# Value projection of an attention trunk kernel: last token-major columns as one set of 512 from two panels, and the fillings of the units spread anew

## The chip, the cores and the metric

One core of a Trainium2 chip runs the program. The metric is the device time of one execution in microseconds, as the median of several runs.

## What is computed

The reference is one layer of a decoder trunk for 512 tokens of width 1024, in float32. A normalised input is multiplied with one wide matrix, and the columns of the product feed three groups of heads:

```python
hn = _rmsnorm(h, g_pre_mix[l])
proj = hn @ w_in[l]
(nq, nkc, nvc, nks, nvs, nkw, nvw, ngate, dq, dk, dv, hq, hf, hi, hg) = jnp.split(proj, split_pts, axis=-1)
o_nsa = _nsa(nq, nkc, nvc, nks, nvs, nkw, nvw, ngate, cmp_pos[l], cmp_w1[l], cmp_w2[l], nsa_slopes)
o_dil = _dilated(dq, dk, dv, dil_slopes)
o_hg = _hgrn2(hq, hf, hi, hg, lower_bounds[l])
mix = jnp.concatenate([o_nsa, o_dil, o_hg], axis=-1) @ w_out[l]
h = h + _rmsnorm(mix, g_post_mix[l])
...
h = h + _rmsnorm(u @ w_down[l], g_post_mlp[l])
gate = jax.nn.sigmoid(_rmsnorm(h, g_ple[l]) @ w_ple_gate[l])
h = h + (p[l] @ w_ple_proj[l]) * gate
```

The change is about the columns `nvw` (128, values of the window attention) and `dv` (384, values of the dilated attention).

## The kernel before, in words

**Numbers in two parts.** Each float32 operand of a large product is split into a high part (`Whi`, `Xhi`, `Uhi`) and the rest (`Wlo`, `Xlo`, `Ulo`). ScalarE rounds into the high part (`hi`, L760), VectorE subtracts to get the low part (`lo`, L1163). A product is three products on TensorE, high by high, low by high, high by low: the helper `three` (L1741 to L1743).

**Panels.** The weights come from memory as panels of 128 x 2048, numbered g. SyncE loads panel g into `raw[:, g % 2]` as soon as panel g-2 has been split; the split parts have two places too, so `hi(g)` waits until TensorE is done with panel g-2 (`last_use`). Panels 0 to 13 are projected one after the other before the attention.

**Jobs.** A job is one bank of results. Of the last panels, 14 to 17, panel 14 holds 256 columns (`nvw` and a third of `dv`) and panel 15 the other 256 of `dv`, for all 1024 rows. There is one job for each of the two panels and each of the four tiles of 128 tokens: eight jobs "V", token-major, 128 tokens by 256 columns, summed over 8 steps k of 128 rows, three products of 256 columns for each. Panels 16 and 17 give three jobs "T" (columns by 512 tokens).

**Units.** These jobs are not done in one go. The attention runs in 24 units u (head group, kind of attention, tile i of queries in the order 3, 0, 2, 1; unit u sees i + 1 tiles of keys) and 4 units of the dilated attention. For a unit TensorE issues the scores (L1927, two groups of heads, k), then a piece of a job, here called the filling (`spread`, the table `fill_of`), then the transposes of unit u-2 (L2051), then a piece of the values (L2063, L2067). VectorE adds the distance table and finds the largest score (L1493), ScalarE takes the exponential with its sum (L933), VectorE normalises in the following unit (L1449, L1450), and ScalarE copies the transposed blocks out (L912; L908 for the dilated units). All jobs of the fillings share bank 7 (`FB`), so a job begins only when the last one has been evacuated: by ScalarE for V jobs (L948), by VectorE for T jobs (L1253). Units 0 to 7 hold one V job each, units 8 to 19 a quarter of a T job each.

**Other work in the units.** `SPLIT_AT` names the units in which a panel is split: 15 in unit 0, 16 in unit 5, 17 in unit 9, 18 (`G_PLE`) in unit 16; both `hi` and `lo` stand at the end of the unit in their engine's queue. Eight products of the per-layer input (`PRODUCTS_BY`) use bank 7 from unit 20 on, with copies by ScalarE (L919). The split of panel 19 (`G_OUT`) is issued by ScalarE ahead of unit 26's exponentials. The third to fifth value sets go from `VN` to their strided places by 16 small copies that SyncE issues.

**Order in a queue.** Each engine takes its instructions in the order in which they are written, and waits with all that is behind. On ScalarE the order in a unit is this:

```python
for u in range(NA + 2):
    ...
        act.wait_ge(s_ev, n + 1)
        nc.scalar.activation(sr, sr, ACT.Exp, bias=mneg[:, n:n + 1], scale=-1.0,
    ...
    for n in spread_ended(u):
        ...
        act.wait_ge(job_done, n + 1)
    ...
    if u >= 2:
        t_copy(u - 2)
    ...
    if u in SPLIT_AT:
        hi(SPLIT_AT[u])
```

## Time and profile before

| what | value |
|---|---|
| runs | 716.79, 717.08, 717.29 us |
| median | 717.08 us |
| profiled execution, its own time | 716.87 us |
| its span | 715.1 us |
| TensorE busy | 694.7 us, 97% |
| VectorE busy | 465.2 us, 65% |
| ScalarE busy | 359.8 us, 50% |
| chain that ended last | 83% TensorE, 8% VectorE, 5% ScalarE |

The times are of whole executions; the profile is of one of them, and all its stamps are microseconds from the start of its span. Busy time of TensorE is an upper bound, since its products are pipelined: one begins while the one before it still drains. So the time that a product costs is read from the distance between the starts of neighbours, not from its duration. A row with a bracket says how long the engine had no work before it, and what ended that.

### The profile page before, as it was taken

Reading aid. Unit: us, or ns where it says so; the run is one execution under the profiler, and the core shown is the slowest. Engines: PE = TensorE matmul, PEld = TensorE weight load, DVE = VectorE, ACT = ScalarE, POOL = GpSimd, SP = SyncE. Lnnn points to the kernel's source line nnn. Section 1 sums busy time; section 2 is a strip of 40 time slices with the busy share of each in tenths; the row PEclk is TensorE's granted clock in tenths of the full one; section 3 lists DMA queues with packets and bytes.
Section 4 is the critical chain, followed back from the end, with each engine's and each line's share of the span. In section 5 each row is a group of like instructions: output and inputs, shape, how many; then the busy total and the mean of one; then the engine's idle time right before and its main releaser. Section 6 shows DMA issues by size and latency. Waiting matters only on the chain.

```text
span 715.1 us, 10138 instructions
## 1 busy us (share of the span) xinstructions
PE 694.7 (97%) x4126; PEld 557.5 (78%) x4126; DVE 465.2 (65%) x680; ACT 359.8 (50%) x559; POOL 12.1 (2%) x21
## 2 busy tenths in 40 slices
PE   5999999999999999999999999999999999999997
PEld 4888888888655556887887888878887888888787
DVE  4589964465766654266369748695568758728844
ACT  6656542656556654338545444453436443256651
POOL 1100000000000000003000000000000000000000
PEclk9999999999999999999999999999999999999999
DMA  9914333330211003831203251134212223223103
GB/s 331 388 30 179 118 119 119 117 119 1 89 59 60 1 2 119 326 115 60 82 36 117 71 214 70 60 118 159 77 59 68 110 88 118 86 91 118 27 37 114
DMA packets 15215, 76.42 MB, mean 107 GB/s; under 512 B 1920, under 2 KB 4000, under 8 KB 7616
## 3 DMA queue, kind: packets, MB, share of 16 engines
q1 hardware_dynamic: 14768, 72.92, 28.4%
q0 software_dynamic: 256, 2.84, 1.0%
q8 instruction: 33, 0.54, 0.3%
q14 instruction: 14, 0.11, 0.0%
q10 hardware_dynamic: 144, 0.00, 0.0%
HBM read 72.61 MB, written 2.10 MB: 104 GB/s over the span
## 4 chain that ended last, share of the span: by engine, by line
PE 83%; DVE 8%; ACT 5%; issue 3%; DMA 1%; DVEq 0%; ACTq 0%
PE bank L1741 25%; PE bank L1743 24%; PE bank L1742 24%; PE bank L1927 2%; DVE Wlo L1163 2%; PE bank L2063 2%; PE bank L2051 2%; ACT Whi L760 1%; ACT arena L933 1%; DMA gpre_s<-gpre 1%; PE bank L1945 1%; PE bank L1855 1%; DVE arena L1375 1%; DVE arena L1709 1%; DVE arena L1253 1%
## 5 line engine op out<-in xcount | busy, mean ns | idle before, releaser
L1741 PE MATMUL bank<-Xhi,Whi 128*128 128x512 f32 (+1 forms) x480 | 188.5, 393 | 10.4 <-DVE Xlo L1286 8.5
L1742 PE MATMUL bank<-Xlo,Whi 128*128 128x512 f32 (+1 forms) x480 | 186.0, 388 | 0.0
L1743 PE MATMUL bank<-Xhi,Wlo 128*128 128x512 f32 (+1 forms) x480 | 186.0, 387 | 0.0
L1741 PEld LDWEIGHTS bank<-Xhi,Whi 128*128 128x128 f32 x480 | 90.7, 189 | 34.8 <-DVE Xlo L1286 8.5
L1741 PE MATMUL bank<-Whi,Uhi 128*128 128x512 f32 (+1 forms) x304 | 116.8, 384 | 0.5 <-DVE Wlo L1163 0.5
L1742 PE MATMUL bank<-Wlo,Uhi 128*128 128x512 f32 (+1 forms) x304 | 114.9, 378 | 0.0
L1743 PE MATMUL bank<-Whi,Ulo 128*128 128x512 f32 (+1 forms) x304 | 114.9, 378 | 0.0
L1743 PEld LDWEIGHTS bank<-Xhi,Wlo 128*128 128x128 f32 x480 | 90.6, 189 | 18.6
L1742 PEld LDWEIGHTS bank<-Xlo,Whi 128*128 128x128 f32 x480 | 90.8, 189 | 17.2
L1163 DVE TENSOR_TENSOR Wlo<-raw,Whi 128x2048 fp32r<-128x2048 f32 x28 | 64.1, 2289 | 42.8 <-ACT Whi L760 42.8
L760 ACT ACTIVATE Whi<-raw 128x2048 fp32r<-128x2048 f32 x28 | 53.6, 1913 | 58.4 <-PE bank L1743 50.8
L1172 DVE TENSOR_TENSOR Wlo<-arena,Whi 128x2048 fp32r<-128x2048 f32 x20 | 45.8, 2289 | 51.0 <-ACT Whi L768 51.0
L1741 PEld LDWEIGHTS bank<-Whi,Uhi 128*128 128x128 f32 (+1 forms) x304 | 57.0, 187 | 14.3 <-DVE Wlo L1172 2.4
L1743 PEld LDWEIGHTS bank<-Whi,Ulo 128*128 128x128 f32 (+1 forms) x304 | 57.0, 187 | 10.7
L1742 PEld LDWEIGHTS bank<-Wlo,Uhi 128*128 128x128 f32 (+1 forms) x304 | 57.0, 188 | 10.6 <-issue 0.2
L768 ACT ACTIVATE Whi<-arena 128x2048 fp32r<-128x2048 f32 x20 | 38.4, 1918 | 51.6 <-PE bank L1743 51.6
L1172 DVE TENSOR_TENSOR Wlo<-raw,Whi 128x2048 fp32r<-128x2048 f32 x15 | 34.3, 2288 | 29.4 <-ACT Whi L768 29.4
L768 ACT ACTIVATE Whi<-raw 128x2048 fp32r<-128x2048 f32 x15 | 28.8, 1917 | 42.2 <-PE bank L1743 39.2
L933 ACT ACTIVATE arena<-arena 128x512 f32<-128x512 f32 (+3 forms) x56 | 32.1, 575 | 33.0 <-DVE arena L1493 30.0
L1741 PE MATMUL bank<-Whi,Xhi 128*128 128x256 f32 (+2 forms) x120 | 39.5, 329 | 1.1 <-ACT arena L948 1.1
L1742 PE MATMUL bank<-Wlo,Xhi 128*128 128x256 f32 (+2 forms) x120 | 38.5, 321 | 0.0
L1743 PE MATMUL bank<-Whi,Xlo 128*128 128x256 f32 (+2 forms) x120 | 38.5, 321 | 0.0
(238 smaller groups left out, 856.8 us busy)
## 6 DMA issues: line engine op xcount, KB each, us to landing
raw<-wst SPq DMA_DIRECT2D x42, 1024.0 KB, 4.7
arena<-wst SPq DMA_DIRECT2D x16, 1024.0 KB, 4.8
arena<-ctab POOLq DMA_DIRECT2D x1, 2624.0 KB, 13.6
arena<-xt SPq DMA_DIRECT2D x4, 512.0 KB, 7.3
arena<-xn SPq DMA_DIRECT2D x4, 512.0 KB, 12.3
arena<-xn SPq DMA_DIRECT2D x1, 2048.0 KB, 8.0
out<-arena SPq DMA_DIRECT2D x7, 256.0 KB, 2.0
raw<-wst SPq DMA_DIRECT2D x2, 512.0 KB, 6.7
```

The costliest lines, as they stand in the source:

```text
L760: nc.scalar.activation(Whi[:, wsl(g), :], raw[:, g % 2, :], ACT.Copy).then_inc(hi_done, 1)
L768: nc.scalar.activation(Whi[:, (n + 1) % 2, :], source, ACT.Copy).then_inc(use_hi, 1)
L933: nc.scalar.activation(sr, sr, ACT.Exp, bias=mneg[:, n:n + 1], scale=-1.0, accum_out=den[:, n:n + 1]).then_inc(p_exp, 1)
L1163: nc.vector.tensor_tensor(Wlo[:, wsl(g), :], raw[:, g % 2, :], Whi[:, wsl(g), :].bitcast(fp32), ALU.subtract).then_inc(lo_done, 1)
L1172: V2.tensor_tensor(Wlo[:, (n + 1) % 2, :], use_ready(q, name)[1], Whi[:, (n + 1) % 2, :].bitcast(fp32), ALU.subtract).then_inc(use_lo, 1)
L1253: V2.scalar_tensor_tensor(out=dst, in0=bank[:, :], scalar=scale, in1=R, op0=ALU.mult, op1=ALU.mult).then_inc(row_evac, 1)
L1741: mm(out_ap, w[0], x[0], start=start, stop=False, **kw)
L1742: mm(out_ap, w[0], x[1], start=False, stop=False, **kw)
L1743: return mm(out_ap, w[1], x[0], start=False, stop=stop, **kw)
L1927: mm(PB[2 * (u % 2) + k][:, 0:(i + 1) * P], T[r, Q0 + g, i * P:(i + 1) * P], T[r, (KS, KW)[b], 0:(i + 1) * P], start=True, stop=True).then ...
L2051: last = nc.tensor.transpose(PB[TRB[k]][:, j * P:(j + 1) * P], SR[:, n % (SRD * NKV), j * P:(j + 1) * P], ident)
L2063: last = mm(PB[OB][k * HD:(k + 1) * HD, s * P:SEQ], V[:, (VS, VW)[b], s, k * HD:(k + 1) * HD], PT[:, grp % 2, k, s, s * P:SEQ], start=(b = ...
```

## The change

Panels 14 and 15 now hold the same 512 columns, panel 14 for rows 0 to 511 and panel 15 for rows 512 to 1023. Four V jobs take the place of eight: for each tile of tokens 8 steps of three products of 512 columns, steps 0 to 3 from panel 14, 4 to 7 from panel 15. An evacuation is two activations of 256 columns, as the two halves go to different places. The fillings of units 0 to 6 hold four steps, those of units 7 and 8 two; T jobs stand in units 9 to 20. Panel 16 is split in unit 7 instead of 5, panel 18 in unit 17 instead of 16; the products of the per-layer input stand in units 21 to 26 instead of 20 to 25; the split of panel 19 moves on ScalarE behind unit 26's exponentials and copies. SyncE issues the 16 small copies ahead of the load of panel 18 instead of behind it.

```diff
--- before.py
+++ after.py
@@ -396,14 +396,12 @@
         t_job(13, 1024, T[:, DQ0 + 2, :], -HD ** -0.5)
         BANK = (0, 1, 2, 3, 0, 1, 2, 3, 0, 1, 2, 3, 1, 2, 3, 0, 1, 2, 3, 1, 0, 2)
         for t in range(TT):
-            jobs.append((14, "V", 0, 256, t, V[:, VW:DV0 + 1, t, :], 1.0))
-        for t in range(TT):
-            jobs.append((15, "V", 0, 256, t, VN[:, t, :, :], 1.0))
+            jobs.append((14, "V", 0, 512, t, (V[:, VW:DV0 + 1, t, :], VN[:, t, :, :]), 1.0))
         for j in range(2):
             t_job(16, j * P, T[:, DK0 + j, :])
         t_job(G_PT, 0, T[:, DK0 + 2, :])
         panel_jobs = {g: [n for n, j in enumerate(jobs) if j[0] == g] for g in range(N_IN)}
-        SPREAD = panel_jobs[14] + panel_jobs[15] + panel_jobs[16] + panel_jobs[17]
+        SPREAD = panel_jobs[14] + panel_jobs[16] + panel_jobs[17]
         H_JOB = [n for n, j in enumerate(jobs) if j[1] == "H"]
         H_PANELS = range(6, 14)
         NARROW = (*H_PANELS, G_PT)
@@ -472,7 +470,7 @@
             if g == 7:
                 steps.append(("state_decay",))
         steps += [("cmp_turn_hidden",), ("nsa",)]
-        PAIRS = (3,)
+        PAIRS = (3, 14)
 
         def last_use(g):
 
@@ -484,12 +482,12 @@
                 return y_mm, 8
             if g < G_MLP:
                 c = g - G_OUT
-                return (half_done, 2 + c // 2) if c % 2 == 0 else (y_mm, 8 + 2 * c + 2)
+                return (half_done, 3 + c // 2) if c % 2 == 0 else (y_mm, 8 + 2 * c + 2)
             if g < G_GATE:
                 c = g - G_MLP
                 return ((dn_mm, 4), (dn_mm, 8), (f_mm, 8 * PAIRED + 6), (f_mm, 8 * PAIRED + 8))[c]
             c = g - G_GATE
-            return (half_done, 4 + c // 2) if c % 2 == 0 else (gt_mm, 2 * c + 2)
+            return (half_done, 5 + c // 2) if c % 2 == 0 else (gt_mm, 2 * c + 2)
 
         def level_pairs(lev):
 
@@ -504,12 +502,12 @@
         NU, N_ROWS = len(units), NKV * len(units)
         NA = NU + TT
         TRB, OB, FB = (4, 5), 6, 7
-        V_AT = {u: u for u in range(8)}
-        T_FROM = 8
+        V_STEPS = (4, 4, 4, 4, 4, 4, 4, 2, 2)
+        T_FROM = 9
         C_SCORES, C_TURN = 3, 11
-        SPLIT_AT = {0: 15, 5: 16, 9: 17, 16: G_PLE}
+        SPLIT_AT = {0: 15, 7: 16, 9: 17, 17: G_PLE}
         PRODUCTS = ((3, 0), (3, 1), (0, 0), (0, 1), (1, 0), (1, 1), (2, 0), (2, 1))
-        PRODUCTS_BY = [min(8, max(0, u - 19) + max(0, u - 23)) for u in range(NA + 2)]
+        PRODUCTS_BY = [min(8, max(0, u - 20) + max(0, u - 23)) for u in range(NA + 2)]
 
         def products_at(u):
 
@@ -519,8 +517,9 @@
 
             return units[u][2] if u < NU else u - NU
 
-        V_JOBS, T_JOBS = panel_jobs[14] + panel_jobs[15], panel_jobs[16] + panel_jobs[17]
-        fill_of = [[(V_JOBS[V_AT[u]], k) for k in range(KT)] if u in V_AT else [] for u in range(NU)]
+        V_JOBS, T_JOBS = panel_jobs[14], panel_jobs[16] + panel_jobs[17]
+        v_steps = [(n, k) for n in V_JOBS for k in range(KT)]
+        fill_of = [v_steps[sum(V_STEPS[:u]):sum(V_STEPS[:u + 1])] for u in range(NU)]
         for m, n in enumerate(T_JOBS):
             for q in range(4):
                 fill_of[T_FROM + 4 * m + q] = [(n, 2 * q), (n, 2 * q + 1)]
@@ -582,7 +581,7 @@
         def use_ended(n):
 
             if n < 0:
-                return ((half_done, 3), (y_mm, 16))[n + 2]
+                return ((half_done, 4), (y_mm, 16))[n + 2]
             q, name = uses[n]
             if name in PANEL:
                 return f_mm, 8 * q + 2 * int(name[1]) + 2
@@ -648,9 +647,9 @@
             sp.dma_start(masks[:, :, :], lmask).then_inc(mask_in, 16)
             for g in range(2, G_OUT + 4):
                 load_panel(g)
-                if g == G_PLE:
+                if g == G_PT:
                     for t in range(TT):
-                        sp.wait_ge(*evac_of(panel_jobs[15][t]))
+                        sp.wait_ge(*evac_of(panel_jobs[14][t]))
                         for r in range(DIL):
                             sp.dma_start(V[32 * t:32 * t + 32, DV0 + 1:DV0 + 3, r, :],
                                          VN[r:P:DIL, t, :, :]).then_inc(v_in, 16)
@@ -922,8 +921,6 @@
                         if u >= NU:
                             for n in products_at(u)[0:1]:
                                 product_copy(n)
-                        if u == NA - 2:
-                            hi(G_OUT)
                         if u < NA:
                             span = slice(0, (units[u][2] + 1) * P) if u < NU else slice(P if u == NU else 0, 512)
                             for k in range(NKV):
@@ -945,12 +942,17 @@
                                 continue
                             act.wait_ge(job_done, n + 1)
                             act.wait_ge(hgo_ev, 2)
-                            nc.scalar.activation(jobs[n][5], PB[FB][:, 0:256].rearrange("p (v e) -> p v e", v=2),
-                                                 ACT.Copy, scale=rs_h[:, jobs[n][4]:jobs[n][4] + 1]).then_inc(job_evac, 1)
+                            for part in range(2):
+                                ins = nc.scalar.activation(jobs[n][5][part], PB[FB][:, 256 * part:256 * part + 256]
+                                                           .rearrange("p (v e) -> p v e", v=2), ACT.Copy,
+                                                           scale=rs_h[:, jobs[n][4]:jobs[n][4] + 1])
+                            ins.then_inc(job_evac, 1)
                         if u >= 2:
                             t_copy(u - 2)
                         for n in products_at(u)[u >= NU:]:
                             product_copy(n)
+                        if u == NA - 2:
+                            hi(G_OUT)
                         if u == NA:
                             hi(G_OUT + 1)
                         if u == 3:
@@ -1986,6 +1988,8 @@
                             pe.wait_ge(rs_done, 1)
                         for n, k in fill_of[u]:
                             g, kind, c, _, t, _, _ = jobs[n]
+                            if kind == "V" and k % 4 == 0:
+                                pe.wait_ge(lo_done, g + 1 + k // 4)
                             if k == 0:
                                 pe.wait_ge(lo_done, g + 1)
                                 if n > SPREAD[0]:
@@ -1994,8 +1998,10 @@
                                 c += k * (P if g in NARROW else 256)
                                 last = three(PB[FB][:, :], W(g, c, c + P), X(k, slice(0, SEQ)), k == 0, k == KT - 1)
                             else:
-                                last = three(PB[FB][:, 0:256], X(k, slice(t * P, (t + 1) * P)),
-                                             W(g, k * 256, (k + 1) * 256), k == 0, k == KT - 1)
+                                last = three(PB[FB][:, :], X(k, slice(t * P, (t + 1) * P)),
+                                             W(g + k // 4, k % 4 * 512, k % 4 * 512 + 512), k == 0, k == KT - 1)
+                                if n == V_JOBS[-1] and k == 3:
+                                    last.then_inc(half_done, 1)
                             if k == KT - 1:
                                 last.then_inc(job_done, 1)
 
@@ -2302,8 +2308,7 @@
     rest = (q[0:2], [(C_KS, P)], q[2:4], q[4:6], [(C_KW, P)], [(C_DQ, P)], [(C_DQ + P, P)], [(C_DQ + 2 * P, P)])
     for m in range(8):
         quarter(6 + m, m // 4, m % 4, rest[m])
-    cols(14, [(C_VW, P), (C_DV, P)])
-    cols(15, [(C_DV + P, 256)])
+    pair(14, [(C_VW, P), (C_DV, 384)])
     cols(16, [(C_DK, 256)])
     out[G_PT, :, :1024] = w_in[:, C_DK + 256:C_DK + 384].reshape(KT, P, P).transpose(1, 0, 2).reshape(P, 1024)
     def mix_rows(k):
```

ScalarE, units 0 and 1, before. Named are the exponentials (L933), the evacuation of a V job (L948) and the high half of a split (L760):

```order
L933 ACTIVATE arena<-arena 128x512 x2
L948 ACTIVATE arena<-bank,st 128x2x128
L760 ACTIVATE Whi<-raw 128x2048
L933 ACTIVATE arena<-arena 128x128 x2
L948 ACTIVATE arena<-bank,st 128x2x128
```

The same place in the changed kernel, where these are L930, L946 and L759:

```order
L930 ACTIVATE arena<-arena 128x512 x2
L759 ACTIVATE Whi<-raw 128x2048
L930 ACTIVATE arena<-arena 128x128 x2
L946 ACTIVATE arena<-bank,st 128x2x128
L946 ACTIVATE arena<-bank,st 128x256
```

The split of panel 15 follows unit 0's exponentials directly; the first evacuation is behind unit 1's, and is two activations.

ScalarE, units 5 to 8, before (L912 are the copies of transposed blocks):

```order
L933 ACTIVATE arena<-arena 128x128 x2
L948 ACTIVATE arena<-bank,st 128x256
L912 ACTIVATE arena<-bank 128x2x128 x2
L760 ACTIVATE Whi<-raw 128x2048
L933 ACTIVATE arena<-arena 128x384 x2
L948 ACTIVATE arena<-bank,st 128x256
L912 ACTIVATE arena<-bank 128x4x128 x2
L933 ACTIVATE arena<-arena 128x256 x2
L948 ACTIVATE arena<-bank,st 128x256
L912 ACTIVATE arena<-bank 128x128 x2
L933 ACTIVATE arena<-arena 128x512 x2
```

Units 6 to 9 in the changed kernel (L911 are the copies):

```order
L930 ACTIVATE arena<-arena 128x384 x2
L911 ACTIVATE arena<-bank 128x4x128 x2
L930 ACTIVATE arena<-arena 128x256 x2
L911 ACTIVATE arena<-bank 128x128 x2
L759 ACTIVATE Whi<-raw 128x2048
L930 ACTIVATE arena<-arena 128x512 x2
L946 ACTIVATE arena<-bank,st 128x2x128
L946 ACTIVATE arena<-bank,st 128x256
L911 ACTIVATE arena<-bank 128x3x128 x2
L930 ACTIVATE arena<-arena 128x128 x2
L911 ACTIVATE arena<-bank 128x2x128 x2
L759 ACTIVATE Whi<-raw 128x2048
```

The split of panel 16 has moved from behind unit 5's work to behind unit 7's; behind it stand unit 8's exponentials, and behind those the evacuation of the last V job. The split of panel 17 stays where it was, at the end of unit 9.

## Rows read from the trace of the kernel before

**Rows 1.** The page, part 1: busy time, share and instructions of each engine

```profile
PE 694.7 (97%) x4126; PEld 557.5 (78%) x4126; DVE 465.2 (65%) x680; ACT 359.8 (50%) x559; POOL 12.1 (2%) x21
```

**Rows 2.** Timeline, TensorE, unit 4's filling: start us, us, engine, line, operation, count [idle <-releaser]

```profile
168.50 0.39 PE L1741 MATMUL bank<-Whi,Xhi 128*128 128x256 f32 x1
...
171.48 0.82 PE L2051 MATMUL bank<-ident_s,arena 128*128 128x128 f32 x6
```

**Rows 3.** Timeline, TensorE, 512-column products before the attention stage, same columns

```profile
141.03 0.39 PE L1742 MATMUL bank<-Xlo,Whi 128*128 128x512 f32 x1
...
146.02 0.39 PE L1743 MATMUL bank<-Xhi,Wlo 128*128 128x512 f32 x1
```

**Rows 4.** Timeline, ScalarE and TensorE, units 0 to 2

```profile
149.85 0.19 ACT L933 ACTIVATION_READ_ACCUMULATOR arena<-arena 128x1 f32 x1
...
152.55 0.39 PE L1741 MATMUL bank<-Whi,Xhi 128*128 128x256 f32 x1
...
155.62 0.92 PE L1927 MATMUL bank<-arena 64*128 64x384 f32 x4
...
157.03 0.36 PE L1741 MATMUL bank<-Whi,Xhi 128*128 128x256 f32 x1 [0.49 <-ACT arena L948]
```

**Rows 5.** Timeline, VectorE, ScalarE and TensorE, units 5 to 7

```profile
178.67 2.29 DVE L1163 TENSOR_TENSOR Wlo<-raw,Whi 128x2048 fp32r<-128x2048 f32 x1 [4.11 <-ACT Whi L760]
...
180.88 0.55 DVE L1493 CUSTOM_DVE_ANT_0 arena<-arena,bank 128x384 f32<-128x384 f32 x1
...
182.69 0.46 ACT L948 ACTIVATE arena<-bank,st 128x256 f32<-128x256 f32 x1
...
183.29 0.36 PE L1741 MATMUL bank<-Whi,Xhi 128*128 128x256 f32 x1 [0.65 <-ACT arena L948]
```

**Rows 6.** Timeline, TensorE, VectorE and ScalarE, units 7 to 9

```profile
186.24 0.38 PE L2051 MATMUL bank<-ident_s,arena 128*128 128x128 f32 x2
...
188.50 0.69 DVE L1493 CUSTOM_DVE_ANT_0 arena<-arena,bank 128x512 f32<-128x512 f32 x1 [0.98 <-PE bank L1927]
...
190.66 0.84 ACT L912 ACTIVATE arena<-bank 128x384 f32<-128x384 f32 x2
...
191.65 0.50 PE L1741 MATMUL bank<-Xhi,Whi 128*128 128x512 f32 x1
...
193.14 0.60 PE L2051 MATMUL bank<-ident_s,arena 128*128 128x128 f32 x4
...
194.10 1.92 ACT L760 ACTIVATE Whi<-raw 128x2048 fp32r<-128x2048 f32 x1
```

**Rows 7.** Waits of TensorE, 146 to 275 us: us in total, times, longest

```profile
PE bank L1741 <- ACT arena L948: 1.1, 2, 0.6
PE bank L2051 <- ACT arena L908: 0.9, 1, 0.9
PE bank L1741 <- ACT arena L919: 0.7, 2, 0.4
PE bank L2034 <- ACT arena L912: 0.6, 1, 0.6
PE bank L2051 <- ACT arena L912: 0.6, 1, 0.6
PE bank L2051 <- ACT arena L942: 0.6, 2, 0.4
PE bank L1741 <- DVE Wlo L1163: 0.5, 1, 0.5
```

**Rows 8.** Timeline, ScalarE in unit 27 and TensorE at the output projection

```profile
269.63 0.72 ACT L933 ACTIVATE arena<-arena 128x512 f32<-128x512 f32 x1 [1.57 <-DVE arena L1474]
...
274.55 0.47 PE L1741 MATMUL bank<-Whi,Uhi 128*128 128x512 f32 x1 [0.52 <-DVE Wlo L1163]
```

**Rows 9.** Timeline, TensorE at the program's start

```profile
8.51 0.80 PE L1741 MATMUL bank<-Xhi,Whi 128*128 128x512 f32 x1 [8.51 <-DVE Xlo L1286]
...
12.52 0.57 PE L1741 MATMUL bank<-Xhi,Whi 128*128 128x512 f32 x1
```

## Prediction

> **What bounds the kernel now.** I read the busy times first. TensorE is busy 694.7 of 715.1 us [rows 1], so a change counts by what TensorE issues and by what it waits for. It runs at its upper clock level: 22 steps between 512-column products take 4.99 us from 141.03 to 146.02, 0.227 each [rows 3], and 512 columns at 2.4 GHz are 0.213. Then I read the timeline around the place that the diff touches, the stage of the 24 attention units and the 4 dilated units after them (146 to 275 us). TensorE there runs unit after unit: scores, one filling, transposes, values. Its waits in the stage come to 5.0 us in total, each under 1 us, all on ScalarE or VectorE [rows 7]. So the stage is TensorE's, but with thin margins: a weight split (1.9 us on ScalarE, then 2.3 us on VectorE) stands in the same queues as the scores, exponentials and evacuations that TensorE needs, and two of those waits, 0.49 and 0.65 us, come right behind a split [rows 4, 5].
>
> The forecast is made against the profiled execution's own time, 716.87 us (span 715.07 and 1.8 around it); the median of the runs is 0.2 us above it. A measurement of this kernel tells about 0.2%, 1.43 us, from no change.
>
> **The products.** Eight fillings of 24 products of 256 columns become nine fillings, seven of 12 and two of 6 products of 512 columns. An old one takes 2.98 us (168.50 to 171.48) [rows 2]. A filling of six 512-column products takes 1.49 (191.65 to 193.14) [rows 6]; 0.11 of it is the first one's longer way after work of another kind (0.50 against 0.39 [rows 3]), which leaves 0.230 each. Twelve then take 0.11 + 12 x 0.23 = 2.87. Old: 8 x 2.98 = 23.84; new: 7 x 2.87 + 2 x 1.49 = 23.07. Gain 0.8 us. The bound below is 0.5, for a few hundredths more on each start, the bound above 1.2: 96 pairs at 2 x 0.1195 against 0.227, with nothing for the ninth start (0.1195 is 2.98 less 0.11, over 24).
>
> What this rests on is the fixed part of a product. The rows give 0.227 less 512 columns at 2.4 GHz (0.213), about 13 ns, and the same for 256 columns. The Trainium skill (TensorE: Matmul & The Clock Gate, "Back-to-back issue gap") puts the spacing at N/2.4 plus 2.5 ns; by that estimate joining 96 pairs gives 0.24 us in place of 1.2. The trace does not agree with that page, and I go by the trace.
>
> **A wait in unit 1.** Before, a filling needed only one panel, and panel 15 was split at leisure after unit 0. Now the second half of the first set of columns is in panel 15, and unit 1 needs it. ScalarE comes to this split behind unit 0's exponentials, which end at 150.0 (149.85 and 0.19 [rows 4]); the evacuation that stood between the two is gone. ScalarE's half takes 1.92 [rows 6], 0.03 are let pass before VectorE's, and that lasts 2.29 [rows 5]: done at 150.0 + 1.95 + 2.29 = 154.25, and TensorE starts some 0.1 later, 154.35. TensorE would be there at 152.55 [rows 4] less the 0.1 saved in unit 0. Wait: 1.9 us. Bounds: 1.5, should ScalarE be done with the exponentials earlier; 3.0, should something hold ScalarE for another microsecond as that evacuation did.
>
> **The wait in unit 2.** It was 0.49 us, on an evacuation held up behind the same split [rows 4]. Now two evacuations follow the end of the filling of unit 1 directly. Last product started, 0.39 until it ends [rows 3], 0.4 for the first evacuation and 0.60 from the start of the second until TensorE goes on (182.69 to 183.29 [rows 5]) are 1.4 us, against 0.23 until the scores and 0.9 of scores (155.62, 0.92 [rows 4]): 0.3. Change: -0.2, between -0.5 and +0.2. Units 4 and 6 wait for two evacuations too, but wider scores and the transposes lie between; I cost these at nothing, and at 0.2 each without that cover.
>
> **The wait in unit 7.** The split of panel 16 stood in unit 5, late in the queues; VectorE took unit 6's scores only at 180.88, and the filling of unit 7 waited 0.65 for the evacuation at 182.69 [rows 5]. The split is now in unit 7, and no evacuation stands in unit 6. Change: -0.65; 0 at the least.
>
> **A wait in unit 9.** This is the large term. The last set of columns ends in unit 8, and unit 9's filling needs its evacuation. ScalarE has it behind unit 8's exponentials, those wait for VectorE's scores of unit 8, and these stand behind the split of panel 16. Counted from the end of unit 7's filling:
> - transposes and copy of unit 5 until ScalarE starts the split: in unit 9 before, 193.14 to 194.10, 0.96 [rows 6], with four transposes; here there are two and the copy is half as wide, so 0.75.
> - ScalarE's half and the step to VectorE 1.95 [rows 6], VectorE's half until its next instruction 2.21 (178.67 to 180.88) [rows 5].
> - from VectorE's scores to the end of both exponentials of unit 8, 2.16 (188.50 to 190.66) [rows 6].
> - first evacuation 0.4, second and release 0.60 [rows 5].
>
> Sum 8.07. What TensorE has to do meanwhile is word for word what it did before from the end of unit 7's filling, 186.24, to the start of unit 9's, 191.65: 5.41 us [rows 6]. Wait: 2.65 us. Bounds: 0.65, the wait of the like place before [rows 5], and 3.0 with the 0.96 and more.
>
> **The later moves.** The last twelve fillings stand one unit later, the products of the per-layer input too; that fills unit 20 as before and puts a product (1.50 us) into unit 26, which had none. No work is added by it. The first product now waits for an evacuation by VectorE instead of following in the widest unit; of the two waits on product copies, 0.7 in total with 0.4 the longest [rows 7], I take the one of 0.4 as gone (0 to 0.7). ScalarE's split of panel 19 moves from ahead of unit 26's exponentials to behind them. Its 1.93 us fit into the 1.57 us that ScalarE idled before unit 27's exponentials [rows 8] plus 1.50 for the product now in unit 26, less some 0.9 that its copy delays them: 2.15. So nothing, 0.2 from being late; without that cover it would cost its whole 1.93. The split of panel 18 one unit later leaves its wait (0.6 [rows 7]) about as it was, between -0.2 and +0.3. On SyncE the 16 small copies now go ahead of the load of panel 18, whose user is eight units away; the load of panel 17 is past before them.
>
> **Sum:** -0.8 + 1.9 - 0.2 - 0.65 + 2.65 - 0.4 = +2.5 us, 719.4 us.
>
> **The rivals.**
> *The waits take up the delay (other side).* If ScalarE and VectorE, not TensorE, set the pace from unit 11 on, TensorE comes later to waits that then shrink. Those left behind unit 9 hold 3.9 us in all [rows 7], all rows but the first. The kernel is no slower once 2.5 us vanish there, and if all vanish it stands at -1.4, 715.5 us. For it: so many waits on the other engines. Against it: the chain to each starts at TensorE's own scores or transposes; ScalarE idled 1.57 us ahead of the last exponentials [rows 8], waiting for work that TensorE had to start.
>
> *One of the two long waits is not there.* If the evacuation in unit 9 comes no later than the one in unit 7 did, its wait is 0.65 and the sum +0.5, 717.4; without the one in unit 1 it is +0.6, 717.5. Either is no change by the bound above. For it: each wait is a difference of chains of 5 to 8 us. Against it: every queue involved takes its instructions in order, and no link has slack.
>
> *TensorE slows after the idle time.* At the program's start, after 8.51 us without work, nine products of 512 columns took from 8.51 to 12.52, 0.445 each [rows 9], the level of 1.2 GHz, against 0.227 later [rows 3]. No wait of the present stage reaches 1 us, so no row shows what an idle time of 2 to 2.7 us does. Were the clock to fall once as at the start, nine products at 0.2 us more are 1.8: 721.2; twice, 723.0. For it: the start. Against it: TensorE does 5 us of work and more on either side of each wait.
>
> The Trainium skill (TensorE: Matmul & The Clock Gate, "What's actually happening") says that idle time returns the engine to half rate. That speaks against this change, which makes the longest idle times of the stage; the start agrees with the page, and what two microseconds do this trace cannot show.
>
> **How the numbers follow.** Forecast 0.72, the delay taken up 0.06, one wait missing 0.14, slower clock 0.08. A part of 0.04 of the forecast lies inside 0.2% too, where the wait in unit 9 comes out over 1.1 us shorter than worked out (towards its bound of 0.65). Faster 0.06, same 0.14 + 0.04 = 0.18, slower 0.68 + 0.08 = 0.76. The forecast alone spans 718.4 to 720.4, a microsecond each way for its unit 1 and unit 9 terms. The range reaches down to 717.2, taking in one wait missing, and up to 721.5, taking in one fall of the clock; 0.06 below and 0.05 or so above are left out.
>
> **What would show it.** In the new trace: no products of 128x256 with the weight tile moving; fillings of 2.87 us; TensorE idle for 1.9 us before unit 1's filling, released by VectorE's half of a split; idle for about 2.6 us before unit 9's, released by ScalarE's evacuation; none in unit 7; product spacing of 0.23 after both. The output projection's first product, at 274.55 before [rows 8], should start near 277.0. The prediction is wrong if unit 9's idle time is under 1 us, or if the two waits are there and that start has moved by less than 1.4 us.

## The result, and the profile after

The changed kernel takes 719.51 us (719.36 to 720.09, 7 runs), the kernel before 717.08 (716.47 to 717.66, 7 runs): a ratio of 1.0036, 95% interval 1.0026 to 1.0046. It is slower by 2.4 us, by about as much as forecast (719.4). The profiled execution took 719.51 us too, its span 717.7.

Busy times of the engines in the changed kernel, the same view as [rows 1]:

```profile
PE 694.8 (97%) x4030; PEld 552.5 (77%) x4030; DVE 465.3 (65%) x680; ACT 359.6 (50%) x559; POOL 12.1 (2%) x21
```

There are 96 matmuls fewer, and TensorE is busy as long as before: what the fillings save is made up by a longer slow start, which is told below, and by small pieces of other work. The span is 2.6 us longer, and the idle time (span less busy) went from 20.4 to 22.9 us. The waits of TensorE from 146 to 278 us (in total, times, longest), against [rows 7]:

```profile
PE bank L1743 <- ACT arena L946: 2.6, 2, 2.4
PE bank L1743 <- DVE Wlo L1165: 2.2, 2, 1.7
PE bank L2057 <- ACT arena L907: 0.9, 1, 0.9
PE bank L2040 <- ACT arena L911: 0.6, 1, 0.6
PE bank L2057 <- ACT arena L939: 0.6, 2, 0.4
PE bank L1743 <- ACT arena L918: 0.3, 1, 0.3
PE bank L2057 <- ACT arena L911: 0.2, 1, 0.2
```

Two waits stand out, 1.7 us on the low half of a split and 2.4 us on an evacuation; before, none reached 1 us. The others are the old ones, two of them smaller (0.3 on a product copy where there were 0.7, 0.2 on L911 where there was 0.6).

The first of them in the timeline, all engines, units 0 and 1:

```profile
150.05 0.71 ACT L930 ACTIVATE arena<-arena 128x512 f32<-128x512 f32 x1
...
150.76 1.90 ACT L759 ACTIVATE Whi<-raw 128x2048 fp32r<-128x2048 f32 x1
...
152.69 2.29 DVE L1165 TENSOR_TENSOR Wlo<-raw,Whi 128x2048 fp32r<-128x2048 f32 x1 [2.83 <-ACT Whi L759]
152.82 0.49 PE L1929 MATMUL bank<-arena 64*128 64x128 f32 x4
...
155.03 0.50 PE L1743 MATMUL bank<-Whi,Xhi 128*128 128x512 f32 x1 [1.72 <-DVE Wlo L1165]
```

Exponential, both halves of the split of panel 15, first product of unit 1's filling: each starts when the one before it in this chain ends. The row of L1929 between them, unit 1's scores, is TensorE's last work before it waits. The second, units 7 to 9:

```profile
185.59 0.38 PE L2057 MATMUL bank<-ident_s,arena 128*128 128x128 f32 x2
...
186.23 1.91 ACT L759 ACTIVATE Whi<-raw 128x2048 fp32r<-128x2048 f32 x1
...
188.17 2.29 DVE L1165 TENSOR_TENSOR Wlo<-raw,Whi 128x2048 fp32r<-128x2048 f32 x1 [2.03 <-ACT Whi L759]
...
190.38 0.68 DVE L1495 CUSTOM_DVE_ANT_0 arena<-arena,bank 128x512 f32<-128x512 f32 x1
...
191.10 0.72 ACT L930 ACTIVATE arena<-arena 128x512 f32<-128x512 f32 x1 [2.96 <-DVE arena L1495]
...
192.53 0.81 ACT L946 ACTIVATE arena<-bank,st 128x256 f32<-128x256 f32 x2
...
193.49 0.47 PE L1743 MATMUL bank<-Xhi,Whi 128*128 128x512 f32 x1 [2.42 <-ACT arena L946]
```

This is the chain of the prediction, from the end of unit 7's filling to the start of unit 9's, 7.90 us long. Unit 7's own filling starts at 184.09 with no bracket: the wait of 0.65 [rows 5] is gone.

**How I compare from here on.** The moment at which TensorE's products become fast after the start differs between executions. In the trace before, ten were slow, 0.41 to 0.43 us from one to the next, the last of them at 12.52 [rows 9] (the first took longer); here thirteen were, until 14.25:

```profile
8.54 0.80 PE L1743 MATMUL bank<-Xhi,Whi 128*128 128x512 f32 x1 [8.54 <-DVE Xlo L1288]
...
13.83 0.63 PE L1743 MATMUL bank<-Xhi,Whi 128*128 128x512 f32 x1
14.25 0.50 PE L1744 MATMUL bank<-Xlo,Whi 128*128 128x512 f32 x1
```

From the first product to the stage it is 138.00 us before and 138.78 here: 0.8 us that have nothing to do with the change. So traces are compared by their *stage*, from unit 0's scores to the first product of the output projection: 146.51 to 274.55 [rows 8], 128.04 us before, and 147.32 to 277.24, 129.92 us after. The change costs 1.88 us there. Behind that product 440.4 to 440.6 us are left in every trace. Each length is that of one profiled execution; one kernel that was profiled twice (eight fillings, below) gave 126.68 and 126.66. The ratios given with the runs are not those of the two medians; the two differ by up to 0.1% where the executions fall into two groups.

### The profile page after: what moved, and what is told of

It reads as the page before. It is cut to its first block, busy times and chain, and to the rows that moved or that the text cites. A ratio compares the mean times of both kernels' runs of the same rounds, so it can differ in the third digit from the quotient of the medians.

```text
span 717.7 us, 9938 instructions
## 1 busy us (share of the span) xinstructions
PE 694.8 (97%) x4030; PEld 552.5 (77%) x4030; DVE 465.3 (65%) x680; ACT 359.6 (50%) x559; POOL 12.1 (2%) x21
## 4 chain that ended last, share of the span: by engine, by line
PE 82%; DVE 8%; ACT 6%; issue 3%; DMA 1%; DVEq 0%; ACTq 0%
PE bank L1743 25%; PE bank L1744 24%; PE bank L1745 24%; DVE Wlo L1165 2%; PE bank L2069 2%; PE bank L1929 2%; PE bank L2057 2%; ACT Whi L759 1%; ACT arena L930 1%; DMA gpre_s<-gpre 1%; PE bank L1947 1%; PE bank L1857 1%; DVE arena L1377 1%; DVE arena L1711 1%; DVE arena L1255 1%
## 5 line engine op out<-in xcount | busy, mean ns | idle before, releaser
L759 ACT ACTIVATE Whi<-raw 128x2048 fp32r<-128x2048 f32 x28 | 53.6, 1913 | 58.4 <-PE bank L1745 50.7
L930 ACT ACTIVATE arena<-arena 128x512 f32<-128x512 f32 (+3 forms) x56 | 32.1, 575 | 27.8 <-DVE arena L1495 26.9
L1743 PE MATMUL bank<-Whi,Xhi 128*128 128x512 f32 (+1 forms) x88 | 34.1, 388 | 1.9 <-DVE Wlo L1165 1.7
L775 ACT ACTIVATE arena<-bank 128x512 f32<-128x512 f32 x28 | 16.5, 588 | 36.1 <-PE bank L1745 36.1
L1495 DVE CUSTOM_DVE_ANT_0 arena<-arena,bank 128x512 f32<-128x512 f32 (+3 forms) x48 | 21.4, 484 | 17.9 <-PE bank L1929 17.9
```

The lines of the kernel that those rows point to most:

```text
L759: nc.scalar.activation(Whi[:, wsl(g), :], raw[:, g % 2, :], ACT.Copy).then_inc(hi_done, 1)
L775: nc.scalar.activation(U[:, f, :], QB[v % 4][:, :], ACT.Relu).then_inc(f_relu, 1)
L1495: V2.tensor_tensor_reduce(out=SR[:, n % (SRD * NKV), 0:w], in0=ntab[:, k * NG + g, SEQ - w:SEQ], in1=PB[2 * (u % 2) + k][:, 0:w], scale=1. ...
L1743: mm(out_ap, w[0], x[0], start=start, stop=False, **kw)
```

## First experiments: the two splits

The changed kernel once more, and three with one split or both moved, five rounds each beside the kernel before (717.86 us, 716.83 to 718.60, 28 runs). *Unchanged:*

> The changed kernel itself, for comparison on the same chip. By the theory (two waits of TensorE in units 1 and 9, of 1.7 and 2.4 us, outweigh 0.8 us of fewer products): 2 to 2.5 us over the kernel before. By the rival that part of the difference is where TensorE's clock happened to rise at the start of the profiled execution (0.8 us later than in the one before): nearer to 1.9.

720.19 us (719.77 to 720.84, 6 runs), ratio 1.0034 [1.0022, 1.0046]. The waits are again 1.72, 0.17 and 2.42 us. The stage of the profiled execution is 131.43 us long, 1.5 more than the first time, and that isn't a wait (see below).

*The split of panel 16 in unit 6:*

```diff
-        SPLIT_AT = {0: 15, 7: 16, 9: 17, 17: G_PLE}
+        SPLIT_AT = {0: 15, 6: 16, 9: 17, 17: G_PLE}
```

> Only the split of panel 16 moves, from unit 7 to unit 6. Theory: VectorE's half then ends before unit 8's scores are there, the evacuation of the last V job is no longer late, and the wait of 2.4 us in unit 9 goes: 2.0 to 2.4 us under the changed kernel. Unit 7's scores are late instead, but no evacuation hangs on them. Rival (the wait in unit 9 is due to the evacuation being two activations, or to ScalarE's load in general): at most 0.5 us under the changed kernel.

718.70 us (717.98 to 719.46, 11 runs), ratio 1.0012 [1.0003, 1.0021]; stage 128.60. The wait in unit 9 shrinks, but to 1.14 us, and the gain over the changed kernel is 1.32 us in the stage (1.5 in the medians) where I had expected 2.0 to 2.4. The split is the cause of that part of the wait, and one unit earlier isn't early enough. VectorE in units 6 to 8 of this kernel:

```profile
185.62 2.29 DVE L1165 TENSOR_TENSOR Wlo<-raw,Whi 128x2048 fp32r<-128x2048 f32 x1 [1.53 <-ACT Whi L759]
187.83 0.41 DVE L1495 CUSTOM_DVE_ANT_0 arena<-arena,bank 128x256 f32<-128x256 f32 x1
...
189.69 0.68 DVE L1495 CUSTOM_DVE_ANT_0 arena<-arena,bank 128x512 f32<-128x512 f32 x1
```

Unit 7's scores now stand behind the split, two normalisations behind them, and unit 8's scores start at 189.69 although TensorE had issued their products from 187.28 on and had begun the filling behind them at 188.34. A queue that was held up for 2.3 us passes a part of the delay on to the next unit. My expectation had let the delay end with unit 7.

*The split of panel 15 ahead of unit 0's exponentials:*

```diff
+                        if u == 0:
+                            hi(15)
                         if u < NA:
...
-                        if u in SPLIT_AT:
+                        if u in SPLIT_AT and u:
                             hi(SPLIT_AT[u])
```

> Only ScalarE's half of the split of panel 15 moves, ahead of unit 0's exponentials. Theory: VectorE's half is done at about 151.5 us of the trace, before TensorE comes to unit 1's filling, and the waits of 1.7 and 0.2 us in units 1 and 2 go: 1.7 to 1.9 us under the changed kernel. Rival (the delay is taken up by waits further on): the two waits go, and the kernel is less than 1 us faster.

717.34 us (716.98 to 719.97, 11 runs), ratio 1.0004 [0.9993, 1.0015]; stage 128.09. The wait in unit 1 is gone, nothing takes its place (the first wait is 0.17 in unit 2), the one in unit 9 is 2.42 as before: 1.83 us less. So the two waits are independent. The median fell by 2.85, more than the stage, and the ratio hardly shows a gain: six executions took 716.98 to 717.34 us, five 718.69 to 719.97 at a lower mean clock, which the third experiments take up. *Both moves:*

> Both moves. Theory: the two waits are independent, the gains add to 3.7 to 4.3 us under the changed kernel, and the kernel is 1.5 to 2.2 us under the one before, which is what fewer products and the waits that the change took away are worth. Rival (the delays are taken up by later waits): the gains don't add, and the kernel is within 1 us of the one before.

716.23 us (715.76 to 718.80, 11 runs), ratio 0.9986 [0.9976, 0.9996]; stage 126.82, 3.10 less than the changed kernel's: 1.32 and 1.83 add up, to 3.1 where I had expected 3.7 to 4.3 (the medians, 4.0 apart, hold starts and falls of the clock too), since 1.14 us of the wait in unit 9 is left. With the two waits repaired the change is faster than the kernel before, by 1.22 us in the stage.

## Second experiments: the single terms

Four kernels on another occasion (before: 717.38 us, 716.93 to 718.43, 35 runs). *The early split in the kernel before*, to see if the repair is a gain without the change:

```diff
 # in the kernel before, ScalarE
+                        if u == 0:
+                            hi(15)
```

> The kernel before, with one edit: ScalarE rounds panel 15 ahead of unit 0's exponentials instead of at the end of unit 0. It asks whether this move is a gain of its own, apart from the change. If the wait of 0.49 us before unit 2's filling came from that split standing in front of unit 1's work, it goes and the stage is 0.3 to 0.5 us shorter than in the kernel before: about 717.4 us where the kernel before has 717.86. Rival: the split now delays unit 0's exponentials and a like wait stands in unit 1 or 2, and the stage is as long as before or longer by up to 0.5.

716.72 us (716.30 to 719.34, 12 runs), ratio 0.9998 [0.9989, 1.0007]; stage 127.56, 0.48 less than before. The wait of 0.49 us [rows 4] is gone, so 0.48 of the 1.22 is the repair and not the change.

*Products cut in two again, everything else as with both moves:*

```diff
-                                last = three(PB[FB][:, :], X(k, slice(t * P, (t + 1) * P)),
-                                             W(g + k // 4, k % 4 * 512, k % 4 * 512 + 512), k == 0, k == KT - 1)
+                                for half in range(2):
+                                    o = k % 4 * 512 + half * 256
+                                    last = three(PB[FB][:, 256 * half:256 * half + 256],
+                                                 X(k, slice(t * P, (t + 1) * P)), W(g + k // 4, o, o + 256),
+                                                 k == 0 and half == 0, k == KT - 1 and half == 1, ...)
```

> The changed kernel with both splits moved (panel 15 ahead of unit 0's exponentials, panel 16 in unit 6), and each product of 512 columns of the V jobs issued as two of 256, same panels, same fillings, same order: 96 product pairs come apart. It measures the first term of the sum by itself. My rows gave 13 ns fixed cost to a product whatever its columns, so 96 x 0.0130, 1.2 us; between 0.8 and 1.3 us longer than the kernel with both moves (stage about 127.9 against 126.8). An estimate from the Trainium skill (TensorE: Matmul & The Clock Gate, 'Back-to-back issue gap', 2.5 ns a product) is 0.24 us, stage 127.1. Should part of it vanish in the waits of later units, the filling lengths still tell the two apart: 12 steps of 2 x 0.1195 are 2.87 + 0.11, against 2.76 + 0.11.

716.81 us (716.69 to 717.43, 11 runs), ratio 0.9994 [0.9985, 1.0002]; stage 127.60, 0.78 more than with wide products. Unit 4's filling with wide products, and then cut in two (start of its first product, start of the transposes behind it):

```profile
168.15 0.50 PE L1745 MATMUL bank<-Whi,Xhi 128*128 128x512 f32 x1
...
171.03 0.82 PE L2059 MATMUL bank<-ident_s,arena 128*128 128x128 f32 x6
```

```profile
168.29 0.39 PE L1745 MATMUL bank<-Whi,Xhi 128*128 128x256 f32 x1
168.51 0.28 PE L1746 MATMUL bank<-Wlo,Xhi 128*128 128x256 f32 x1
...
171.27 0.82 PE L2062 MATMUL bank<-ident_s,arena 128*128 128x128 f32 x6
```

2.88 against 2.98 us: 0.10 for 12 pairs, 8 ns a pair. Seven whole and two half fillings make 0.80, of which 0.06 vanish in a wait (1.08 in unit 9 in place of 1.14). That is just under my 0.8 to 1.3. The 13 ns of fixed part that I had given to a product of either width was too much: it took the wide product at 0.227 us from another stretch, and in the fillings it takes (2.88 - 0.11) / 12 = 0.231, against 2 x 0.1195 for two narrow ones. The estimate from the Trainium skill (TensorE: Matmul & The Clock Gate, "Back-to-back issue gap") was 0.24 us, a third of what was measured. That section calls its formula the one of an isolated product; in this stream, in which every product brings its own weights, it counts too little.

*The split of panel 17 in unit 13:*

```diff
 # against the kernel with both moves
-        SPLIT_AT = {0: 15, 6: 16, 9: 17, 17: G_PLE}
+        SPLIT_AT = {0: 15, 6: 16, 13: 17, 17: G_PLE}
```

> The changed kernel with both splits moved, and the split of panel 17 in unit 13 instead of 9. Theory: the wait of about 0.6 us for a copy of transposed blocks in unit 11 is due to that split, as the waits in units 1 and 9 were due to theirs, so it goes: 0 to 0.6 us under the kernel with both moves. Rival: every place for a split costs TensorE a wait of this size, and the wait comes back in units 13 to 15: no difference, or up to 0.6 longer.

715.94 us (715.60 to 718.56, 12 runs), ratio 0.9991 [0.9980, 1.0002]; stage 126.75, 0.07 less than with both moves. The rival holds: the wait of 0.62 in unit 11 is gone, and 0.67 stands at 213.25, behind the moved split in VectorE's queue (its half runs there from 210.21 on, a subtraction for `Ulo` follows at 212.42, and TensorE waits for that one). A row of its waits:

```profile
PE bank L2071 <- DVE Ulo L1459: 0.7, 1, 0.7
```

*Eight fillings of 12 wide products*, all later work back where the kernel before had it, so that only the joining of the columns is left:

```diff
-        V_STEPS = (4, 4, 4, 4, 4, 4, 4, 2, 2)
-        T_FROM = 9
+        V_STEPS = (4,) * 8
+        T_FROM = 8
-        SPLIT_AT = {0: 15, 6: 16, 9: 17, 17: G_PLE}
-        PRODUCTS_BY = [min(8, max(0, u - 20) + max(0, u - 23)) for u in range(NA + 2)]
+        SPLIT_AT = {0: 15, 6: 16, 9: 17, 16: G_PLE}
+        PRODUCTS_BY = [min(8, max(0, u - 19) + max(0, u - 23)) for u in range(NA + 2)]
```

> The changed kernel with both splits moved, and the V jobs in eight fillings of 12 products of 512 columns (units 0 to 7) instead of seven and two short ones; the column-major jobs, the split of panel 18 and the products of the per-layer input are back in the units where the kernel before had them. So of the change only the joining of the columns is left. Theory: the wait of 1.14 us moves one unit earlier and is smaller, about 0.45, as the evacuation is then not behind unit 8's exponentials; one filling start (0.11) less; the wait of 0.4 on a product copy is back. Together 0.3 to 0.7 us under the kernel with both moves, and 1.9 to 2.3 under the kernel before. Rival: the wider filling in unit 7 and an evacuation of two activations hold unit 8 up by a microsecond as well: no gain, or a loss of up to 0.5.

The stage is 126.68 us: 0.14 less than with both moves (expected 0.3 to 0.7), 1.36 less than before. The wait is 0.48 in unit 8 in place of 1.14 in unit 9; but the waits on a product copy (0.40) and on L911 (0.63 in place of 0.18) are back. So the new spreading of the fillings neither cost nor gained much by itself. Against the kernel before with the early split, 127.56, whose other waits are the same to 0.04 us in sum, joining the columns alone is worth 0.88.

And yet, with the shortest stage so far, the median is 718.02 us (715.41 to 718.39, 12 runs), ratio 0.9998 [0.9989, 1.0007]: no gain. Four executions took 715.41 to 716.45 us, at a granted clock of 0.999 or 1.0; eight took 717.92 to 718.39, all at 0.998.

## Third experiments: a clock that falls

The mean granted clock of an execution has two limits. In the profiles it stands at 1.00 in the first microseconds too, where products are 0.43 us apart, so it says nothing of the slow start. And it covers the end of the span: with both moves it is 0.999, and the only stretch below 1.00 lies behind TensorE's last product, from 712 us on (0.87, then 0.50). A mean of 0.998 or less stood beside a fall in the stage in the two profiles that have one (0.998 and 0.997), and in no profile without; for the executions that weren't profiled, the fall is inferred.

How many executions had a mean granted clock of 0.998 or less: none of 84 of the kernel before (28, 35 and 21), 3 of 12 with the early split in it, 5 of 11 with the early split in the changed kernel, 3 of 11 with both moves, 2 of 11 with panel 16 earlier alone, 5 of 12 with panel 17 later, none of 11 with the products cut in two, 8 of 12 with eight fillings. In the changed kernel it was 4 of 7 and 4 of 6.

One such execution is profiled, the second measurement of the changed kernel, with the stage of 131.43 us. TensorE alone, columns: stretch, its length, busy (count), granted clock, DMA share, GB/s:

```profile
162.00:166.00 4.00, 4.00 (x59) 1.00 0.04 12
166.00:168.00 2.00, 2.00 (x6) 0.61 0.00 0
168.00:170.00 2.00, 2.00 (x6) 0.54 0.00 0
170.00:174.00 4.00, 4.00 (x18) 1.00 0.09 25
```

and its timeline there:

```profile
162.57 0.70 PE L1929 MATMUL bank<-arena 64*128 64x256 f32 x4
163.11 2.76 PE L2030 MATMUL bank<-arena 64*128 64x32 f32 x48
165.80 0.50 PE L1743 MATMUL bank<-Whi,Xhi 128*128 128x512 f32 x1
166.14 0.39 PE L1744 MATMUL bank<-Wlo,Xhi 128*128 128x512 f32 x1
166.37 0.57 PE L1745 MATMUL bank<-Whi,Xlo 128*128 128x512 f32 x1
166.73 0.63 PE L1743 MATMUL bank<-Whi,Xhi 128*128 128x512 f32 x1
167.16 0.63 PE L1744 MATMUL bank<-Wlo,Xhi 128*128 128x512 f32 x1
```

From about 166.4 to 169.8 us the clock is at its lower level, 1.2 GHz, and products are 0.43 us apart; the filling takes 4.44 us in place of 2.87. TensorE had no long idle time just before: it did unit 3's scores (64 rows) and then 48 products of 64x32. I took these 3.2 us of small work to be what the fall follows, and tested it. Three kernels on a third occasion (before: 717.55 us, 716.96 to 718.47, 21 runs).

*Eight fillings once more, unchanged:*

> The kernel with eight fillings of 12 wide products once more, unchanged, on another occasion. Its 12 executions fell into two groups: four of 715.4 to 716.5 us, eight of 717.9 to 718.4 with a mean granted clock of 0.998, and the kept profile is of the first group. Theory: in the second group TensorE's clock falls once to half, as in the kept profile of the second measurement of the changed kernel, where 3.4 us at half rate began right behind unit 3's scores and its 48 products of 64x32. Then both groups come again, and a profile of the slower one shows half rate at that same place of the program (unit 3's filling) and a span about 2 us longer. Rival: the groups belonged to that one occasion, or the half rate stands anywhere in the program.

716.24 us (715.62 to 718.47, 11 runs), ratio 0.9990 [0.9980, 1.0000]. Both groups came again, with 4 of 11 in the slower one; with the first measurement 12 of 23. The median jumped from 718.0 to 716.2 with nothing changed. The profile is of the faster group, so where the clock falls in this kernel it doesn't show; that half stayed open.

*The small products parted:* 24 of them, half of unit 3's filling, the other 24, the other half.

```diff
                             if u == C_SCORES:
-                                cmp_scores()
-                            spread(u)
+                                cmp_scores((0, 1))
+                                spread(u, 0, 2)
+                                cmp_scores((2, 3))
+                                spread(u, 2, 4)
+                            else:
+                                spread(u)
```

> The kernel with eight fillings, and in unit 3 the 48 small products (64x32) are no longer in one piece behind the scores: 24 of them, six products of 512 columns of the filling, the other 24, the other six. TensorE has the same work. Theory that the fall of the clock belongs to the 3.2 us of small products in one piece (scores of 64x256 and then the 48): no execution has a clock of 0.998 any more, all lie at 715.4 to 716.6 us, the median near 715.8, 1.6 to 1.9 us under the kernel before. Price: VectorE gets the small products 1.45 us later and unit 4's scores with them; 0 to 0.3 us. Rival: the fall has to do with other things (idle times before or the moment of the start), and half of the executions or more still stand at 718 us.

716.52 us (715.88 to 717.04, 11 runs), ratio 0.9982 [0.9973, 0.9991]. No execution is below 0.999, and none above 717.1 us. How much that proves depends on what it is set against. Beside the 12 of 23 of both measurements without the parting, none of 11 would come by chance some 2 or 3 times in 1000; beside the 4 of 11 of the same occasion alone, 4 or 5 times in 100. And the kernel with the products cut in two had none of 11 either, with the 48 in one piece. So the parting is likely to matter, and isn't shown to. The stage is 126.94 us, 0.26 longer: the price of the parting. The median is 1.0 us below the kernel before, where I had expected 1.6 to 1.9, and 0.28 above the unparted kernel of the same occasion; the ratio is the lowest here, but its interval overlaps with those of the unparted kernel and of both moves.

*The same parting in the changed kernel, nothing else:*

> The changed kernel with the same parting of unit 3's 48 small products, nothing else. It asks how much of the change's loss is idle time and how much a clock that fell in some of its executions (four of seven had 0.996 to 0.998 at the first measurement, four of six at the second). Theory: the loss is the two waits, so the waits of 1.72 and 2.42 us stay, executions at 0.996 to 0.998 are gone, and the median is at the lower end of the changed kernel's, 719.2 to 719.9 us, still 2 us over the kernel before. Rival: the falls made up the loss, or come from the long waits themselves: then either the median drops to 718.5 or less, or the clocks of 0.996 to 0.998 are still there.

720.79 us (720.42 to 720.89, 5 runs), ratio 1.0043 [1.0031, 1.0056]; clocks of 0.997 and 0.998 in four of five; stage 130.92. My expectation was wrong: here parting doesn't help, and the rival, that the falls come from the long waits themselves, has its trace. Timeline and stretches of TensorE in unit 9:

```profile
194.10 0.47 PE L1743 MATMUL bank<-Xhi,Whi 128*128 128x512 f32 x1 [2.42 <-ACT arena L946]
...
195.33 0.56 PE L1745 MATMUL bank<-Xhi,Wlo 128*128 128x512 f32 x1
195.70 1.05 PE L2057 MATMUL bank<-ident_s,arena 128*128 128x128 f32 x4
196.68 0.70 PE L2069 MATMUL bank<-arena 128*64 128x128 f32 x4
197.31 1.64 PE L1929 MATMUL bank<-arena 64*128 64x384 f32 x4
```

```profile
192.00:194.00 2.00, 0.00 (x0) 1.00 0.02 4
194.00:196.00 2.00, 1.90 (x8) 0.85 0.09 26
196.00:198.00 2.00, 2.00 (x10) 0.50 0.50 85
198.00:200.00 2.00, 2.00 (x9) 0.80 0.77 279
```

1.3 us after the wait of 2.42 us had ended, in the middle of the filling, the clock fell, again for 3.4 us; scores that take 0.92 us [rows 4] took 1.64. From the start of unit 9's filling to the end of the stage this trace is 0.71 us longer than the changed kernel's, and its wait of 0.63 in unit 11 is gone: the fall cost 1.34 us, and a later wait took up nearly half of it.

## Why the prediction was right, and where not

All lengths of the stage.

- **Products: right,** though the fixed part behind the upper bound was too large (see above). -0.8 was forecast. The fillings before run 3.06, 3.07, 2.95, 2.96, 2.98, 2.97, 2.97 and 2.95 us, 23.91 in sum; after 2.94, 2.95, 2.83, 2.87, 2.88, 2.87, 2.86 and twice 1.50, 23.20: -0.71. The experiment with products cut in two gives 0.78 for the 96 pairs.
- **Unit 1: right,** 1.72 for 1.9 (1.5 to 3.0), and shown by the split moved away.
- **Unit 2: right,** 0.49 to 0.17, -0.32 for -0.2.
- **Unit 7: right,** -0.65.
- **Unit 9: right, 0.23 too long:** 2.42 for 2.65. The chain's links were 0.64, 1.94, 2.21, 2.15 and 0.96, 7.90 for 8.07, and TensorE had 5.48 us to do where I had 5.41. Most of the error is in the first link, 0.64 for 0.75.
- **Later moves: mis-sized.** I forecast -0.4, the wait on a product copy; it went (-0.40). The split of panel 18, costed at nothing (-0.2 to +0.3), gave 0.44 more: its wait fell from 0.62 to 0.18, beyond my bound. Against that stand 0.28 us on TensorE that I had left out, in small pieces: by the distances between starts less the waits, the transposes take 19.93 us in sum for 19.80, and the weight products outside the V fillings 30.45 for 30.33.
- **The split of panel 19: right.** It fitted ahead of unit 27's exponentials with more to spare than forecast, 0.65 us for 0.2:

```profile
269.75 1.92 ACT L759 ACTIVATE Whi<-raw 128x2048 fp32r<-128x2048 f32 x1
272.32 0.72 ACT L930 ACTIVATE arena<-arena 128x512 f32<-128x512 f32 x1 [0.65 <-DVE arena L1476]
```

The whole: waits from 5.12 us (all of the stage's brackets) to 7.43, +2.31; fillings -0.71; the rest +0.28: +1.88. The forecast for the same was +2.5. The median moved by 2.43 all the same. So the agreement of 719.4 with 719.51 is partly luck: the mechanism was right and the sum 0.6 too long. What fills the rest isn't traced. In the two profiles it is the later end of the slow start (0.8); falls of the clock can't be all of it, for the executions at a mean clock of 1.0 took 719.36 to 719.51 us, 2.4 over the kernel before, and 719.77 and 719.98 the second time, some 2.0 over. The output projection's first product, forecast near 277.0 and found at 277.24, agrees by the same luck: 0.8 of its 2.69 us are the start.

**The rivals.** That later waits take the delay up: no; behind unit 9 they shrink by 0.86, and 0.84 of that is the two waits which moved work took away (the eight fillings bring both back). But the mechanism exists: the wait in unit 11 took up 0.63 us of the delay when the clock fell in unit 9. One of the two waits missing: no. The slower clock, given 0.08: it happens, by the mean clocks in 8 of the changed kernel's first 13 executions, but not as I had it. I had a fall right behind each wait, nine products long, at 1.8 us. The two in the profiles lasted 3.4 us and cost 1.5 and 1.3 us; one came behind 48 small products, the other 1.3 us behind the end of the 2.42 us. Four traces have this wait, and one of them a fall behind it; behind the 1.72 us none does. So my argument against it, that TensorE works for 5 us and more on either side of each wait, fails in one trace of four.

The Trainium skill (TensorE: Matmul & The Clock Gate, "What's actually happening") says that idle time brings half rate back. One of the four traces agrees, three don't show it. That section says also that the level depends on how busy the engine has lately been. The fall behind the small products may be a case of it; no run here shows that.

**What stays open.** Why the kernel before never had a mean clock of 0.998 in 84 executions although it has the same 48 products, and with the early split had 3 in 12: the early split removes a wait of 0.49 us and shifts the rest. That the moment matters at which the stretch comes is a guess that fits the start, where the same changed kernel had thirteen slow products in one execution and seven in another. Where the clock fell in the executions at 0.998 of the other six kernels no trace shows. And in the first measurement of the changed kernel an execution at a clock of 0.996 took 719.46 us and one at 1.0 took 719.48, so there a fall isn't seen in the time; an earlier end of the slow start would make up for it, but neither's start is known.

## To carry to other kernels

Joining narrow products saved 8 ns a pair here, 0.8 us in all; the same edit let one set of columns depend on two panels, and the two waits from that cost five times as much (1.72 and 2.42). Before joining, walk every in-order queue between the split and the evacuation that a filling waits for; the repair is to put the split ahead of the work that it would hold up. For panel 15 that removed the wait; for panel 16 one unit earlier left 1.14 us of 2.42. And look at each execution's granted clock, not at the median alone: one and the same kernel (eight fillings) measured 718.0 and 716.2 us on two occasions.

## What the runs showed that I had not expected

- TensorE's granted clock fell to half for 3.4 us in the middle of the program in two profiles. It cost 1.5 us in one (131.43 against 129.92 with the same waits); in the other 1.34, of which a later wait took up 0.63. By the mean clocks this happened in none of 84 executions of one kernel and in four of five of another. The two groups of the eight fillings lie 2.0 to 2.3 us apart; no trace shows what the slower one holds.
- It fell 0.6 us after the stretch of 64x32 products and 1.3 us after the wait of 2.42 us had ended: with TensorE already back at wide products both times.
- At the start 6 to 14 products were slow in the thirteen traces of these kernels: some 1.6 us (8 products at 0.2) between two executions. Two kernels were profiled twice, with 13 and 7, and 6 and 9.
